# Handing out projection matmuls by shares: twice the share two steps behind a group's end, 1.75 times three steps behind it

### What does this kernel compute?

```python
def hybrid_mixer(h, w_in, b_forget, sinks, rel_table, w_branch, w_out):
    proj = jnp.einsum('bsd,de->bse', h, w_in)          # S = 2048, D = 1024
    qa, ka, va, qb, kb, vb, fb, qc, kc, vc, gates = jnp.split(proj, split_points, axis=-1)
    o_a = sliding_window_sink_attention(...)           # A: own chunk and 2 before, 8 heads of 64
    o_b = forgetting_attention(...)                    # B: causal, 8 heads of 64
    o_c = chunked_relpos_attention(...)                # C: own chunk of 64 and 8 before, 8 heads of 64
    y = jnp.einsum('bskw,kwd->bskd', jnp.stack([o_a, o_b, o_c], axis=2), w_branch)
    g = jax.nn.sigmoid(gates.reshape(b, s, 3, 1024))
    return jnp.einsum('bsd,de->bse', jnp.sum(g * y, axis=2), w_out)
```

### What does the change do?

The share of each step is 1, except that in the runs of B and C (`stop` false) the step two behind a group's last one has 2.0, and the step three behind it 1.75. The filler due by step i is the total times the running sum of shares over their whole sum. A share that would lie beyond the pair's last step is not given. The run of A (`stop` true) keeps equal shares.

```diff
     def run_steps(steps, filler, total, stop=True):
         n = len(steps)
+        share = [1.0] * n
+        if not stop:
+            for i in range(n):
+                if steps[i]["fin"] is not None:
+                    for (d, w) in ((2, 2.0), (3, 1.75)):
+                        if i + d < n:
+                            share[i + d] = w
+        due = list(itertools.accumulate(share))
         given = 0
         cool = -1
         for i in range(n):
...
             if filler is not None and i > cool:
-                want = total * (i + 1) / n
+                want = total * due[i] / due[-1]
                 while given < want:
                     c = next(filler, None)
```

More of the change, by code:

```diff
@@ L1 @@
+import itertools
 import numpy as np
```

### Where does the old version spend its time?

How to read it: one execution, slowest core, us unless ns; L and a number is a source line. 1 busy time by engine, 2 the same in 40 slices (tenths; PEclk the granted TensorE clock), 3 DMA queues, 4 the chain that set the end, 5 groups by cost and what they waited for, 6 DMA issues and landing times.

```text
span 2687.1 us, 41392 instructions; the slowest of 8 cores (2675.7 to 2687.1 us)
## 1 busy us (share of the span) xinstructions
PE 2543.1 (95%) x15104; PEld 1233.7 (46%) x15104; DVE 1084.4 (40%) x1615; ACT 1034.2 (38%) x1390; POOL 278.9 (10%) x342
## 2 busy tenths in 40 slices
PE   3889999989999999999989999999999999999998
PEld 1435555544444444444443455555444444444443
DVE  2553443444445423232264444354444462222316
ACT  2466776662223410101144677766422243011012
POOL 2411000000001200000130100000000030000002
PEclk8899999999999999999999999999999999999999
DMA  9203321202225343433431001022122243222213
GB/s 214 47 15 61 65 37 25 64 13 36 36 39 139 57 85 56 71 63 63 87 111 29 16 14 21 17 62 31 18 36 36 47 121 55 40 40 40 40 32 126
DMA packets 66517, 148.02 MB, mean 55 GB/s; under 512 B 6592, under 2 KB 19456, under 8 KB 64272
## 3 DMA queue, kind: packets, MB, share of 16 engines
q0 software_dynamic: 55712, 99.76, 23.3%
q1 hardware_dynamic: 10608, 45.61, 4.8%
HBM read 228.12 MB, written 16.97 MB: 91 GB/s over the span
## 4 chain that ended last, share of the span: by engine, by line
PE 88%; issue 3%; DMA 3%; DVE 3%; ACT 3%; DVEq 0%; POOL 0%; ACTq 0%; POOLq 0%
PE ps L380 71%; PE ps L378 16%; DMA sb_WS<-wada 1%; DMA sb_WS<-win 1%; DVE sb_OS L409 1%; ACT sb_PT L390 1%; ACT sb_RD L390 1%; DVE sb_XT L399 0%; ACT sb_HT L390 0%; DVE sb_W L403 0%; DVE sb_TMPF L399 0%; DVE sb_RD L394 0%; DMA sb_WS<-wfi 0%; DVE sb_W L409 0%; ACT sb_TMPF L390 0%
## 5 line engine op out<-in xcount | busy, mean ns | idle before, releaser
L380 PE MATMUL ps<-sb_HT,sb_WS 128*128 128x512 bf16 (+1 forms) x5760 | 1331.3, 382 | 33.9 <-DMA sb_WS<-win 11.8
L380 PEld LDWEIGHTS ps<-sb_HT,sb_WS 128*128 128x128 bf16 (+1 forms) x5760 | 549.8, 98 | 701.5 <-issue 75.4
L390 ACT ACTIVATE sb_TMPF<-ps 128x512 f32<-128x512 f32 x388 | 231.2, 597 | 1136.1 <-PE ps L380 1134.3
L390 ACT ACTIVATE sb_PT<-ps 128x1024 bf16<-128x1024 f32 (+1 forms) x494 | 483.9, 986 | 311.6 <-PE ps L378 308.6
L380 PE MATMUL ps<-sb_W,sb_WS 128*128 128x512 bf16 x1920 | 418.0, 379 | 0.8 <-DVE sb_W L394 0.7
L378 PE MATMUL ps<-sb_PT,sb_W 128*128 128x512 bf16 (+4 forms) x1212 | 283.4, 339 | 46.4 <-DVE sb_OS L409 21.2
L394 DVE TENSOR_TENSOR sb_W<-ps,sb_TMPF 128x512 bf16<-128x512 f32 x176 | 121.4, 692 | 483.7 <-PE ps L380 471.5
L380 PEld LDWEIGHTS ps<-sb_W,sb_WS 128*128 128x128 bf16 x1920 | 187.5, 98 | 226.8 <-issue 1.8
L378 PE MATMUL ps<-sb_W 128*128 128x512 bf16 (+7 forms) x1212 | 257.4, 339 | 0.0
L399 DVE SCALAR_TENSOR_TENSOR sb_XT<-ps,sb_modT,sb_XT 128x512 f32<-128x512 f32 x256 | 186.5, 748 | 154.3 <-PE ps L380 154.0
L409 DVE CAST sb_W<-ps 128x512 bf16<-128x512 f32 (+1 forms) x176 | 121.2, 690 | 261.7 <-PE ps L380 252.2
(11 more groups left out here) (57 smaller groups left out, 1221.2 us busy)
## 6 DMA issues: line engine op xcount, KB each, us to landing
sb_WS<-wada POOLq DMA_DIRECT2D x48, 512.0 KB, 8.4
sb_WS<-wfi POOLq DMA_DIRECT2D x44, 512.0 KB, 5.3
sb_WS<-wmg POOLq DMA_DIRECT2D x48, 384.0 KB, 5.0
sb_XT<-x SPq DMA_DIRECT2D x8, 2048.0 KB, 18.7
sb_WS<-win POOLq DMA_DIRECT2D x60, 256.0 KB, 4.5
sb_WS<-wfo POOLq DMA_DIRECT2D x24, 512.0 KB, 5.3
xs<-sb_XT SPq DMA_DIRECT2D x4, 2048.0 KB, 6.8
sb_XT<-xs SPq DMA_DIRECT2D x4, 2048.0 KB, 16.3
```

Source lines behind the costliest of these rows:

```text
L380: r = e.matmul(o, lhsT=l, rhs=rr, start=st, stop=sp)
L390: return P.op("act", lambda e, o=out, i=in_, f=func, kw=kw: e.activation(out=o, in_=i, func=f, **kw), reads=reads, writes=writes)
```

### What were the times without the change?

| | before |
|---|---|
| timed runs | 2710.59, 3057.37 and 3122.42 us (median 3057.37) |
| profiled execution, its own time | 2688.61 us |
| span of the slowest core in it | 2687.1 us (the others 2675.7 to 2680.2) |
| PE busy | 2543.1 us, 95% of the span |
| DVE busy | 1084.4 us, 40% |
| ACT busy | 1034.2 us, 38% |
| mean granted TensorE clock, slowest core | 0.983 |

### What did the forecast say?

TensorE was taken as nearly full where the change acts, with idle time only in B pairs. Covered copy waits (-6 us) and thinner steps (+2 us) sum to -4 us, giving 2692 us, range 2665 to 3110 us.

### Did it help?

Faster: a run takes 0.74% less time than it did.

| | before | changed |
|---|---|---|
| median of 18 timed runs | 2715.76 us | 2697.77 us |
| shortest timed run | 2707.09 us | 2687.21 us |
| ratio, 95% interval | | 0.9926 [0.9906, 0.9945] |
| cores of the profiled execution | 2675.7 to 2687.1 us | 2663.3 to 2688.7 us |

The kernel became faster by 0.74%, about 20 us, with an interval from 15 to 26 us (the ratio's ends times 2715.76). Single runs scatter up to 3157.03 us before and 2948.67 us after the change, when the cores of one die are granted less TensorE clock than the others; the ratio leaves those out.

A forecast was written before the change was run, and what follows sets the result against it.

The forecast's parts named there:

- The C pairs have nothing to give: Mixer C pairs that still have filler: TensorE was busy 123.00 of 123 us, so no gain there.
- The B pairs hold 27.4 us of idle TensorE: Mixer B pairs: TensorE busy 205.47 of 220 us in layer 0, 213.11 of 226 in layer 1, leaving 14.5 + 12.9 idle.
- About 12 us of the 21.2 us of copy waits are reachable, and half is covered, -6 us: Value products after a group's end wait for VectorE's PSUM copies, 38 places; about 12 us reachable, half covered: -6 us.
- The costly waits, 5.0 us around one place, lie at a pair's boundary, out of reach: Step after a pair's last group lies in the next pair, without extra share; copies there cost 5.0 us, 2.4 in one wait.
- Thinner steps give 2 us back: Ordinary B steps and each pair's first steps get 0.87 of their old filler; 2 us put back.
- The strongest way to the other side: Thinner ordinary steps let TensorE run up against ScalarE's exponentials; if those 19.4 us of waits doubled, time near 2710 us.
- within 2%: Whole kernel: measured time stays within 2% of the kernel before, chance 0.95.
- the range's upper end of 3110 us: Whole kernel: timed executions before reached 3122.42 us with the same instructions; the change does nothing about that spread.

### Why was the prediction right in its verdict and too small in its size?

The main cause of the gain: at the end of a group in the B pairs, TensorE waited for VectorE to copy two PSUM banks out and then for exponentials that ScalarE could only start after the reciprocal. The change puts projection matmuls into exactly these two steps. That shortened the eight B pairs by 15.1 us (475.3 to 460.2). With the share two steps behind the end alone they were 11.6 us shorter, with the share three steps behind it alone 1.5 us. With the same two shares moved to five and six steps behind the end the B pairs became 6.7 us longer and the kernel 0.18% slower. Some of these differences are clock: with each pair's length multiplied by its granted clock, by estimate, they are -13.5, -11.7, -2.7 and +3.2 us.

To see where TensorE stood still, the gaps between its matmul records in the B pairs were summed by step, each step running from one exponential's start to the next (mean of the six cores of each profiled execution whose trace holds all matmul records, worked out from the traces):

| idle TensorE in the B pairs, us | before | changed | only two steps behind | only three steps behind | moved to five and six |
|---|---|---|---|---|---|
| two steps behind a group's end, within the pair | 19.5 | 11.3 | 7.6 | 20.7 | 18.9 |
| three and four steps behind it | 3.5 | 0.2 | 4.6 | 0.6 | 5.3 |
| the first two steps of a pair | 9.1 | 9.9 | 9.9 | 9.2 | 10.0 |
| all other steps | 3.8 | 4.3 | 4.3 | 3.8 | 4.3 |
| sum | 36.0 | 25.7 | 26.5 | 34.3 | 38.6 |

- **The C pairs have nothing to give: right.** They last 40.67 and 40.94 us with and without the change, and with the shares in the B pairs alone the kernel kept a ratio of 0.9947 [0.9923, 0.9971].
- **The B pairs hold 27.4 us of idle TensorE: too little.** The two stretches it was read from were shorter than the B pairs; they cut off the start and the end. Cut at the pairs' own ends, the core that they were read from shows 18.3 and 16.9 us (241.40 - 223.09 and 237.60 - 220.74), and the other cores with all records nearly the same.
- **About 12 us of the 21.2 us of copy waits are reachable, and half is covered, -6 us: mis-sized.** The steps two behind a group's end, within the pairs, held 19.5 us of idle time, of which 8.2 went; the copy waits gave 7.9 us (21.2 to 13.3). Another 3.4 us went in the steps three and four behind the end. The forecast had put these on the cost side: it took the waits for the exponential as a limit that thinner steps would run into, where part of them is the second link of the same chain. With the copies cut to a quarter of their columns and equal shares, the idle time of these steps rose from 3.5 to 10.3 us; with the changed shares it was 0.3 us.
- **The costly waits, 5.0 us around one place, lie at a pair's boundary, out of reach: misread.** The stretch covered most of one pair and the start of the next. Its waits of 2.0 and 2.4 us are those at the end of a pair's short first group, inside the pair: in the trace the first is met by the value product of the step two behind it. There the change does act, but little: filler goes out in pieces of two matmuls, and this step went from 2 to 4 in layer 1 and stayed at 4 in layer 0. Long copy waits of this kind are still 1.5 to 1.9 us, since the last multiplications of the pair before (1.48 us) and evictions (1.39 us) stand ahead of the copies on VectorE.
- **Thinner steps give 2 us back: about 1.3 us.** The first two steps of a pair lost 0.8 us and the other steps 0.5 us.
- **The strongest way to the other side, that the 19.4 us of exponential waits double: it did not happen.** They fell to 18.2 us, and rose to 23.4 us with the shares five and six steps behind the end.

The sum should have read -11.6 us of idle time behind the groups' ends and +1.3 us elsewhere, -10.3 together, instead of -6 and +2. The B pairs shortened by 4.8 us more than that. By the estimate above 1.6 us of it is clock. The other 3.2 us may be the stops themselves: in the trace a single matmul after a gap takes 0.38 us, two in a row 0.59 us, so a stop costs about 0.17 us beside the gap, and on one core 67 waits for copies and exponentials became 49, which is 3.1 us by estimate. No run tests this. The time as a whole fell by 20 us, 5 more than the B pairs show; the interval of the ratio reaches down to 15 us, and the kernel with the shares in B alone lost 14.2 us on another chip. Whether the 5 us are chance or clock was not settled.

The stated time, 2692 us, lies 6 us from the measured median of 2697.77, and within 2% was the case that came; the range's upper end of 3110 us was set by the scatter of single runs, not by the change. That the stated time came so near is luck: it is 4 us below a base of 2696 us, where the kernel before had a median of 2715.76 us, and a base 20 us too low and a gain 16 us too small nearly cancelled.

The Trainium skill, Perfetto Trace Analysis, section Optimization Strategy, says that the same gap coming back on the engine that should be saturated can mean that there is too little SBUF or PSUM for the next tile. The trace agrees: 19.5 of 36.0 us of idle time stood two steps behind the ends of groups, where the next group's value product needs the two banks that the copies still read.

The Trainium skill, PSUM — Partial Sum Buffer, section Engine vs sequencer instructions, says that VectorE's queue is strictly first in, first out. The trace agrees, in the kernel before at the third group's end of the second B pair of layer 0: the last matmul into the two banks ended at 291.23 us, but the copies began at 292.52, right behind the evictions of 1.39 us that had been queued first.

### What carries over to other kernels?

When independent work is spread as filler between dependent steps, find the steps in which a wait returns and put the surplus there: right behind the point where accumulators have to be emptied it gained 15 us here, and the same surplus three steps later cost 7 (13.5 and 3 us at equal clock). Count what each step really gets: filler in pieces of two matmuls rounds the shares, so that a share of 2.0 left one step at 4 matmuls and took another from 2 to 6. Price such a wait by the whole chain behind it, not by the engine named in the wait: cutting the copies from 681 to 291 ns took 10.2 us off TensorE's idle time two steps behind the ends, but 6.7 us came back one and two steps later, and the B pairs became 6.7 us shorter, while filler covered both links. Cut a stretch at the program's own boundaries before subtracting busy time from it, and place a wait by its step before calling it out of reach.

### What was not expected of the hardware?

The same kernel before took 2707 to 2717 us in most timed runs of the main comparison and 2686 to 2691 us in most runs beside the experiments. In the profiled execution of the changed kernel, the cores of one die were granted 0.977 to 0.982 of the clock and took 2681.5 to 2688.7 us, those of the other 0.986 to 0.993 and 2663.3 to 2670.4 us. A gain of 15 us is smaller than such differences between dies, so that pair lengths on the cores were the better ruler for it. At a granted clock of 1.00 a B pair's length repeats from core to core to 0.05 us in both kernels; where it differed by 1 to 3 us, the mean granted clock of that pair was 0.92 to 0.97, with part of the pair at the lower of the clock's two levels (1.2 instead of 2.4 GHz).
